# Moving one gate unit behind each attention step, and one broadcast of a gate row behind the first MLP half

### What does this kernel compute?

```python
# first block: attention in 3 dilated groups of 8 heads, beside pooling and gates
mod = c @ w_ada[l] + b_ada[l]
h = rmsnorm(x, norm_g[l]) * (1.0 + scale[:, None]) + shift[:, None]
proj = h @ w_in[l]
qkv, z_attn, u_pool, z_pool, g_attn, g_pool = jnp.split(proj, SPLIT_POINTS, axis=-1)
...
o, lse = dilated_window_attention(qkv[:, :, gi, 0], qkv[:, :, gi, 1], qkv[:, :, gi, 2],
                                  dil, win // dil, bias_g)
...
merged = jax.nn.sigmoid(g_attn) * y_attn + jax.nn.sigmoid(g_pool) * y_pool
# second block, odd layer: window attention, output projection, MLP
y = merge_heads(window_attention(q, k, v, k_c, v_c, od_sink[j])) @ od_w_out[j]
x = sublayer_residual(x, y, g1, ln_g[i, 0], ln_b[i, 0])
x = sublayer_residual(x, sq_relu_mlp(x * (1.0 + sc2) + sh2, mlp_w1[i], mlp_w2[i]), g2, ln_g[i, 1], ln_b[i, 1])
```

### What does the change do?

The wait of the second strip, the order of gemv turn 9, the first logits and the gate units, and the place of the last `gate_rows` and its `take_rows` change; its banks are 4 and 5 instead of 6 and 7.

```diff
-        ROW_BANKS = {2: (0, 1), 3: (0, 1), 4: (4, 5, 6, 7), 5: (4, 5), 6: (6, 7)}
+        ROW_BANKS = {2: (0, 1), 3: (0, 1), 4: (4, 5, 6, 7), 5: (4, 5), 6: (4, 5)}
...
                 elif e:
-                    pool.wait_ge(sum_step, sums_to(Q_B - 2))
+                    pool.wait_ge(gemv_done, Q_B)
                 pool.dma_start(strip[e][:, :, :, :],
...
             pe.wait_ge(load_k, 16)
+            gemv_turn(9)
+            pe.wait_ge(mod_done, 10)
+            all_taken(pe, before[U_GATES])
             pe.wait_ge(anti_done, 1)
...
-                if n < 2:
-                    taken(pe, before[U_GATES] - 2 + n)
...
             logits(0)
-            gemv_turn(9)
-            col_unit(U_GATES, h_hi, h_lo, S, before[U_GATES])
-            pe.wait_ge(mod_done, 10)
             for n, (h2, qt) in enumerate(steps):
                 prob_transposes(n, 0, 0)
...
-                if n + 1 < len(steps):
-                    col_unit(U_GATES + n + 1, h_hi, h_lo, S, before[U_GATES + n + 1])
+                col_unit(U_GATES + n, h_hi, h_lo, S, before[U_GATES + n])
...
-            gate_rows((M1 + 40,), ROW_BANKS[6])
             pe.wait_ge(wa_o, PAIRS // 2)
             for u in range(U_OD, U_M1):
                 row_unit(u, o_hi, o_lo, range(NT), before[u])
-            pe.wait_ge(rowb_done, 6)
             turn_half(4, (0, 1))
             col_half(U_M1, 0, a_hi, a_lo, before[U_M1], t0=LN_T0[4])
+            gate_rows((M1 + 40,), ROW_BANKS[6])
...
-                if u == U_GATES - 1:
-                    gemv_take(9)
                 b = before[u]
...
+            gemv_take(9)
...
-                gate_unit(n)
+                if n:
+                    gate_unit(n - 1)
                 split_hi(U_GATES + n + LEAD)
+            gate_unit(7)
...
-            take_rows(6)
             for u in range(U_OD, U_M1):
                 split_hi(u + LEAD)
             norm_part(4, 0, 2)
             affine_half(4, 0)
+            take_rows(6)
```

### What does the profiler show before the change?

One profiled execution on the slowest core, in us unless ns is written; L12 is line 12 of the kernel. 1 busy time (PEld: TensorE's weight loads), 2 busy tenths in 40 slices (PEclk: granted clock), 3 DMA queues, 4 the chain that ended last, 5 costly groups with the idle time before them and its releaser, 6 DMA issues.

```text
span 1382.1 us, 24518 instructions
## 1 busy us (share of the span) xinstructions
PE 1311.0 (95%) x10521; PEld 1212.9 (88%) x10521; DVE 844.4 (61%) x1288; ACT 579.9 (42%) x891; POOL 101.3 (7%) x153
## 2 busy tenths in 40 slices
PE   5999999999999999879899999999999999899997
PEld 2899999999888778669899898898999899899997
DVE  1767755575454356547765556645678886666666
ACT  2533355534754335515422322313164664534441
POOL 0011110000011111110100000000000110000000
PEclk8899999999999999999999999999999999999999
DMA  9987885445245544254443544535235102455550
GB/s 347 327 292 243 271 238 160 138 143 183 65 152 182 170 154 135 93 183 153 164 141 108 153 136 143 160 106 169 93 123 182 33 1 92 153 169 179 175 179 31
DMA packets 163880, 218.39 MB, mean 158 GB/s; under 512 B 6030, under 2 KB 141589, under 8 KB 163638
## 3 DMA queue, kind: packets, MB, share of 16 engines
q1 hardware_dynamic: 140196, 148.11, 32.9%
q0 software_dynamic: 22880, 67.42, 15.2%
q10 hardware_dynamic: 698, 1.32, 0.3%
HBM read 215.70 MB, written 1.12 MB: 157 GB/s over the span
## 4 chain that ended last, share of the span: by engine, by line
PE 80%; DVE 7%; DMA 4%; ACT 4%; issue 3%; SPq 1%; POOL 0%; DVEq 0%; ACTq 0%
PE bank L1287 30%; PE bank L682 12%; PE bank L699 9%; PE bank L732 7%; PE bank L715 4%; PE bank L1365 2%; DMA graw_b<-in_w_mod 2%; DVE wlo L2013 2%; PE bank L1380 2%; DMA pre<-in_w_ada 2%; PE bank L793 2%; PE bank L1200 1%; PE bank L978 1%; ACT whi L1443 1%; PE bank L1129 1%
## 5 line engine op out<-in xcount | busy, mean ns | idle before, releaser
L2013 DVE TENSOR_TENSOR wlo<-raw,whi 128x2048 fp32r<-128x2048 f32 x131 | 297.7, 2275 | 108.0 <-ACT whi L1443 107.9
L1443 ACT ACTIVATE whi<-raw 128x2048 fp32r<-128x2048 f32 x131 | 248.6, 1900 | 224.3 <-PE bank L1287 151.5
L1287 PE MATMUL bank<-whi,m_hi 128*128 128x256 f32 x640 | 179.6, 281 | 6.1 <-DVE m_lo L2599 5.8
L1287 PE MATMUL bank<-wlo,m_hi 128*128 128x256 f32 x640 | 178.6, 279 | 0.0
L1287 PE MATMUL bank<-whi,m_lo 128*128 128x256 f32 x640 | 178.6, 279 | 0.0
L1287 PE MATMUL bank<-a_hi,whi 128*128 128x256 f32 (+1 forms) x448 | 149.5, 334 | 0.0
L1287 PE MATMUL bank<-a_lo,whi 128*128 128x256 f32 (+1 forms) x448 | 149.5, 334 | 0.0
L1287 PE MATMUL bank<-a_hi,wlo 128*128 128x256 f32 (+1 forms) x448 | 149.1, 333 | 0.0
L1287 PEld LDWEIGHTS bank<-whi,m_hi 128*128 128x128 f32 x640 | 121.8, 190 | 7.6 <-DVE m_lo L2599 7.0
L1287 PEld LDWEIGHTS bank<-wlo,m_hi 128*128 128x128 f32 x640 | 120.9, 189 | 0.1
L1287 PEld LDWEIGHTS bank<-whi,m_lo 128*128 128x128 f32 x640 | 121.0, 189 | 0.0
(11 more groups left out here) (407 smaller groups left out, 3134.5 us busy)
## 6 DMA issues: line engine op xcount, KB each, us to landing
raw<-in_mlp_w SPq DMA_DIRECT2D x64, 1024.0 KB, 5.2
graw_b<-in_w_mod POOLq DMA_DIRECT2D x80, 512.0 KB, 4.9
raw<-in_w_in SPq DMA_DIRECT2D x32, 1024.0 KB, 7.1
raw<-in_ev_w_in SPq DMA_DIRECT2D x12, 1024.0 KB, 5.2
pre<-in_w_ada SPq DMA_DIRECT2D x16, 512.0 KB, 10.3
graw_a<-in_w_mod POOLq DMA_DIRECT2D x16, 512.0 KB, 7.1
raw<-in_od_w_qkv SPq DMA_DIRECT2D x6, 1024.0 KB, 4.9
graw_a<-in_w_ada POOLq DMA_DIRECT2D x8, 512.0 KB, 7.0
```

Of the source, the lines that this page charges most:

```text
L1287: mm = nc.tensor.matmul(o, x, y, start=(k == 0 and i == 0), stop=(k == KT - 1 and i == 2))
L1443: nc.scalar.activation(split_pair(u, kt * cols)[0], landing(u, kt * cols), ACT.Copy).then_inc(hi_done, 1)
L2013: nc.vector.tensor_tensor(split_pair(u, n)[1], landing(u, n), bf(whi[u % HI], n), ALU.subtract).then_inc(lo_done, 1)
```

### What were the times without the change?

| | |
|---|---|
| median of 3 runs | 1387.5 us (1384.2 to 1393.71) |
| profiled execution | 1384.2 us, span 1382.1 us |
| TensorE matmuls, busy | 1311.0 us, 95% of the span |
| TensorE weight load | 1212.9 us, 88% |
| VectorE | 844.4 us, 61% |
| ScalarE | 579.9 us, 42% |
| GpSimd | 101.3 us, 7% |
| granted TensorE clock, mean | 0.983 |

### What happened to the run time?

Slower: a run takes 0.59% more time than it did.

The changed kernel takes 1393.82 us (median of 20 runs, 1389.22 to 1399.33), the kernel before 1384.82 us (median of 20 runs, 1378.74 to 1394.28). The ratio is 1.0059 with a 95% interval of 1.0041 to 1.0077, so 8.2 us slower (5.7 to 10.7); the two medians themselves lie 9.0 us apart.

The account below looks back on a forecast made before the run. TensorE was taken to bound the kernel (95% busy). About +3.3 us in attention and about 1.9 us for the moved broadcast summed to +5.2 us, giving 1392.5 us, range 1387 to 1398.

Parts of the forecast that it names:

- The later strip load delays the first logits: Start of attention: second strip load waits for block 9's last gemv, logits move to about 193.0 us, about 1.5 us added idle.
- The first softmax is uncovered, and the gate unit comes back at the end: First attention step: TensorE idles about 1.3 to 2 us; with the delayed first logits, together about +3.3 us.
- Nothing else in attention: Attention steps: the sum has no further term beyond the about +3.3 us.
- That strip: Step 4 of attention, second strip of the third pair of heads: the prediction gave it no term.
- Taking the broadcast out of its old place only leaves a gap: Odd layer, ahead of the output projection: removing 16 broadcast matmuls (1.95 us) gains nothing, as VectorE's low part releases the projection.
- In its new place it costs 1.9 us, and ScalarE's delay is absorbed by the lead of three units: Behind the first MLP half: broadcast costs about 1.9 us; weight splits, delayed some microseconds, should be absorbed by the lead.
- The strongest way to the other side: Projection starts earlier without broadcasts, first logits held less as the strip lands sooner: about 1386.5 us; no separate chance given.

Follow-up runs that it names:

- the attention part alone: The changed kernel with the last gate_rows and take_rows back in their old places; 1389.11 us, ratio 1.0032 to the kernel before.
- the broadcast part alone: The kernel before with only the last gate_rows and take_rows moved behind the first MLP half; 1388.91 us, ratio 1.0043 to the kernel before.

### Why was the prediction right in its direction and low in its size?

The main cause of the slowdown has two halves of like size, as far as the intervals tell, both of them waits on TensorE. The new order of the gate units uncovers the first attention step: with the attention part alone the kernel took 4.4 us more (1.9 to 6.8), and with the gate units back in their old order, and all else of that part kept, only 0.7 us more (1.7 less to 3.2 more). And ScalarE's copy of the moved broadcast delays the first MLP pass: with the broadcast part alone the kernel took 5.9 us more (2.8 to 9.0), and with ScalarE copying the row four units later 1.4 us less than before (3.7 less to 1.0 more).

The prediction said 5.2 us more in all; the change was measured at 8.2 us (5.7 to 10.7). That the predicted 1392.5 us lie only 1.3 us under the measured 1393.82 us is in part luck: the sum was added to 1387.5 us, a median of three runs, which lies 2.7 us above the 1384.82 us of twenty (and 1387.5 and 5.2 make 1392.7). Point by point:

- *The later strip load delays the first logits; about 1.5 us of idle time.* The size is right (1.16 + 0.32 us, less 0.27 before, is 1.2). The prediction named two waits that would take about as long, this strip and the gemv row with its modulation. It was the gemv row and the modulation that held the logits, until 192.32 us; the strip had landed at 191.7 us.
- *The first softmax is uncovered, and the gate unit comes back at the end; together 3.3 us.* Right, as far as idle time goes. From the end of unit 23, the last weight unit ahead of the gates, to the transposes of the first step's second head TensorE took 11.27 us in the kernel before (190.79 to 202.06), of which gate unit 0 took 5.53, so 5.74. With the new order and the clock at its upper level it took 9.07 us without that unit (in an execution of the attention part alone, with only a weight load held back later on), 3.3 us more.
- *Nothing else in attention* (the sum has no further term there). This step failed by two terms. The granted clock was at the lower level from 192.8 to 199.6 us, right behind the gaps, and the same stretch then took 11.03 us: 2.0 us more than the 9.07. The Trainium skill ("TensorE: Matmul & The Clock Gate", section "What's actually happening") says that the clock gate follows how busy TensorE has been. The traces agree in part: the clock stayed at 1.00 once the gaps were filled with matmuls that nobody reads, but also in one execution with the gaps left open. So it is no fixed price: with the same order it was 6.8 us at the lower level in one execution, 3.4 us in another and none in a third, and no difference in the time of the whole kernel shows it. The second term is 1.5 us ahead of the logits of step 4, where the strip of the third pair of heads lands after 8.9 us in place of 7.4.
- *That strip* stood in the sum at nothing. One of TensorE's own instruction loads fell among its packets. With the attention part alone and 112 more instructions of TensorE ahead of the steps the load left that strip, which then landed after 7.6 us with a wait of 0.27 us, and two other strips that now met such a load made TensorE wait 1.22 and 1.44 us. Holding back the weight load that ran beside the strip changed nothing (8.9 us, 1.53 us of waiting). The Trainium skill ("Runtime: NRT & Kernel Launch", section "Instruction fetch mechanics") says that an engine's instructions are refilled in blocks of 16 KiB by a DMA queue of the sequencer, and that crossing a block is mostly hidden. The trace agrees with the size (83 packets, 1.36 MB on that queue, so 16.4 KB each), but here a load had a cost that was not hidden, by way of the strip.
- *Taking the broadcast out of its old place only leaves a gap.* Right: TensorE stands 1.74 us there, until VectorE ends, as before.
- *In its new place it costs 1.9 us, and ScalarE's delay is absorbed by the lead of three units.* This step failed in both halves. TensorE had no wait at the place itself, but it had one of 2.7 us three units further on, in the fifth unit of the MLP, and that wait could have hidden the broadcast. And the lead covers the weights, but not the chain from one hidden unit to the next, in which a weight split stands ahead of each hidden unit in the queues. The timeline of ScalarE in the changed kernel, then two lines of VectorE:

```profile
1202.81 1.09 ACT L1645 ACTIVATE Y<-bank 128x512 f32<-128x512 f32 x2 [5.83 <-PE bank L773]
1203.78 1.92 ACT L1439 ACTIVATE whi<-raw 128x2048 fp32r<-128x2048 f32 x1
1205.59 0.60 ACT L1892 ACTIVATE relu<-bank 128x512 f32<-128x512 f32 x1
1208.66 0.63 ACT L1894 ACTIVATE m_hi<-sq 128x512 fp32r<-128x512 f32 x1 [2.48 <-DVE sq L2594]
1209.20 1.90 ACT L1439 ACTIVATE whi<-raw 128x2048 fp32r<-128x2048 f32 x1
1211.00 0.58 ACT L1892 ACTIVATE relu<-bank 128x512 f32<-128x512 f32 x1
1214.06 0.63 ACT L1894 ACTIVATE m_hi<-sq 128x512 fp32r<-128x512 f32 x1 [2.48 <-DVE sq L2594]
...
1216.41 0.57 ACT L1892 ACTIVATE relu<-bank 128x512 f32<-128x512 f32 x1
...
1221.80 0.57 ACT L1892 ACTIVATE relu<-bank 128x512 f32<-128x512 f32 x1
```

```profile
1211.13 2.29 DVE L2011 TENSOR_TENSOR wlo<-raw,whi 128x2048 fp32r<-128x2048 f32 x1 [1.11 <-ACT whi L1439]
1213.34 0.69 DVE L2594 TENSOR_TENSOR sq<-relu 128x512 f32<-128x512 f32 x1
```

ScalarE stands 5.83 us for the broadcast, in which the next weight split, started at 1187 us in the kernel before, could have run. From there the chain runs round: split on ScalarE (whi, 1.90 us), low part and square on VectorE (wlo and sq, 2.29 and 0.69 us), copy of the square on ScalarE (m_hi, 0.63 us), next split. The relu is done before the square's turn comes. The period is 5.40 us, in the kernel before too, and a unit of TensorE takes 5.7 us in that stretch (48 of the 162 matmuls from 1202.53 to 1221.84), so a delay is made up by only 0.3 us a unit. The first of these copies (1208.66) starts 6.1 us after the second unit of TensorE, where it was 4.3 us before, and TensorE meets the delay at the fifth unit, where it waits 4.4 us in place of 2.7. With ScalarE's copy of the broadcast moved behind the fourth unit that wait is 0.8 us: the 1.95 us of the broadcast are then made up by 1.9 us less of waiting, and 0.1 us of cost is left. So the broadcast was nearly free; its reader was not.

The terms, 3.3 us of uncovered waits and 1.5 us for the strip, 1.95 us of broadcast and 1.7 us of longer wait, add up to 8.5 us, with 0 to 2 us for the clock on top. That agrees with the measured 8.2 us within its interval; of the two halves, 4.8 us of terms stand against 4.4 us measured for the attention part, and 3.65 us against 5.9 us (2.8 to 9.0) for the broadcast part. The two profiled executions are not a clean check of the sum: neighbouring matmuls of 128x256 started 118 ns apart in the last MLP in one and 113 ns in the other, and from the fifth unit to its last matmul TensorE took 160.1 us in the kernel before and 155.4 us in the changed one, which gave back some 4.7 us there.

The strongest way to the other side that the prediction named, an earlier projection and an earlier strip, came in part and bought nothing: the first strip landed 7.0 us after its issue in place of 8.0, but the gemv row and the modulation held the logits, and the projection still waited for VectorE.

### What carries over to other kernels?

When work moves, follow the engine that reads its result: an engine that waits in its own queue for a piece off the path holds back everything behind it, and a chain whose period is close to the bottleneck's hardly catches up. Work that stands between a product and its softmax is cover; moved behind the last step, where nothing waits, it only uncovers the first. And a DMA that lands with a tenth of a microsecond to spare is a wait in waiting: the strip of step 4 landed 0.13 us ahead of its logits in the kernel before (233.30 and 233.43 us), and a shift in TensorE's instruction stream was enough to make it late.

### What did the runs show of the hardware that was not expected?

- A single instruction load of 16 KB (0.94 us for its packet) made TensorE wait 1.2 to 1.65 us for a strip of 768 KB, each of the six times that it fell among the packets of one of the later three pairs of strips 1.7 us or more before their end: they took 6.8 to 7.8 us then, and 5.7 to 6.6 us otherwise, also where a load fell in their last 0.4 us.
- Gaps of 1.16 and 0.32 us, with 0.6 us of matmuls between them, were followed by the lower clock in three executions (for 6.8, 3.4 and 3.4 us) and not in a fourth. A gap of 1.74 us ahead of the output projection was followed by it in one execution of three.
- The spacing of equal matmuls was 113 or 118 ns over long stretches at a granted clock of 1.00, and differed between executions of the same code. What sets it stays open.
